# The first weight unit of each layer on unnormed tokens, its banks scaled afterwards

## The edit

The norm weight is applied to the tokens first (`weigh_mix`, in layer 0 after the transposes, in layer 1 right after each residual add), the first unit is multiplied with these tokens, and the norm factor is applied afterwards: to `hn` in place once both tiles of the first unit are done, and to their two banks. VectorE adds seven of the eight tiles of squares, and TensorE multiplies the sum and the last tile with `mean_d` between the two tiles of the first unit. The split of the second unit moves ahead of the root on ScalarE and ahead of the reciprocal on VectorE.

```diff
-                if m >= SQUARES_BEHIND:
-                    add_square(m - SQUARES_BEHIND)
             flip_parameters(0)
-            for m in range(KD - SQUARES_BEHIND, KD):
-                ins = add_square(m)
-            done(ins, "ln_mix", 0)
...
                 for m in range(XBC):
-                    project(("xbc", l, m), l, m, "xbc", lambda k: hn[:, k], KD, normed(m == 0, 16 * l))
+                    project(("xbc", l, m), l, m, "xbc", lambda k: hn[:, k], KD,
+                            (lambda k: pe.wait_ge(weighed, KD * l + k + 1)) if m == 0 else None)
+                    if m == 0:
+                        out = begin("ln_mix", l)
+                        pe.wait_ge(mix_sum, (KD - 2) * (l + 1))
+                        mm(out[:, 0:T], mean_d[:, :], rs[:, 1, :], start=True, stop=False)
+                        pe.wait_ge(sq_ready, 16 * l + KD)
+                        done(mm(out[:, 0:T], mean_d[:, :], sq[:, KD - 1], start=False, stop=True), "ln_mix", l)
...
             for l in range(LAYERS):
+                high_win(l, 0)
                 rms(("ln_mix", l), 0)
...
                     out = filled(kind, l, m)
+                    if kind == "xbc" and m < 2:
+                        act.wait_ge(scaled_ready, 2 * l + m + 1)
...
-                for i in range(WSLOTS - 1):
-                    high_win(l, i)
+                high_win(l, 1)
...
+            def weigh_mix(l, k):
+
+                V.tensor_scalar(hn[:, k, :], xT[:, k, :], col(l, PA, "ln_mix", k), None, ALU.mult).then_inc(weighed, 1)
+
+            def add_mix_square(l, m):
+
+                n = (KD - 2) * l
+                dve.wait_ge(sq_ready, 16 * l + m + 1)
+                if m > 1:
+                    dve.wait_ge(mix_sum, n + m - 1)
+                tt(rs[:, 1, :], sq[:, 0] if m == 1 else rs[:, 1, :], sq[:, m], ALU.add).then_inc(mix_sum, 1)
...
+            link(V.tensor_copy(par[:, 0, 0:PA_ROWS], filled("par", 0)[:, 0:PA_ROWS]))
+            for m in range(KD):
+                evacuated("x", m)
+                weigh_mix(0, m)
+            for m in range(1, KD - 1):
+                add_mix_square(0, m)
             keep_parameters(0)
...
-            def normed(name, l, gain):
-                evacuated(*name)
+            def normed(l):
+
+                evacuated("ln_mix", l)
                 link(V.reciprocal(rs[:, 0, :], rs[:, 0, :]))
+                raw_tiles = [filled("xbc", l, m) for m in range(2)]
                 for k in range(KD):
-                    stt(hn[:, k, :], xT[:, k, :], col(l, PA, gain, k), rs[:, 0, :], ALU.mult, ALU.mult
-                        ).then_inc(hn_ready, 1)
+                    tt(hn[:, k, :], hn[:, k, :], rs[:, 0, :], ALU.mult).then_inc(hn_ready, 1)
+                for out in raw_tiles:
+                    tt(out[:, 0:T], out[:, 0:T], rs[:, 0, :], ALU.mult).then_inc(scaled_ready, 1)
...
             for l in range(LAYERS):
-                normed(("ln_mix", l), l, "ln_mix")
+                low_win(l, 0)
+                normed(l)
                 for k in range(KD):
                     dve.wait_ge(hx_hi_ready, KD * l + k + 1)
                     tt(hx_lo[:, k], hn[:, k], hx_hi[:, k].bitcast(F32), ALU.subtract).then_inc(hx_lo_ready, 1)
-                low_win(l, 0)
...
                             evacd(tt(xT[:, m, :], xT[:, m, :], filled("fd", m)[:, 0:T], ALU.add), "fd", m)
+                            evacuated("fd", m)
+                            weigh_mix(1, m)
                         if i + FSLOTS < len(FFN):
                             low_weights(j + FSLOTS)
+                        if w == "ffn_w_down" and i % 2 and last[1] >= 2:
+                            add_mix_square(1, last[1] - 1)
```

More of the change, by code:

```diff
@@ L56 @@
 PAR_TILES = ((0, 4), (4, 7), (7, 11), (11, 14))
-SQUARES_BEHIND = 3
 PAR_LATE_AT = 5
@@ L516, in trunk @@
         sq_ready = sem("sq_ready")
+        weighed = sem("weighed")
+        mix_sum = sem("mix_sum")
+        scaled_ready = sem("scaled_ready")
         hn_ready = sem("hn_ready")
@@ L1105, in flip_parameters @@
                     done(ins, "par", g)
[L1107 to L1112, removed]
             for m in range(KD):
@@ L1119, in _ @@
                 done(ins, "x", m)
-                if m >= SQUARES_BEHIND:
-                    add_square(m - SQUARES_BEHIND)
             flip_parameters(0)
-            for m in range(KD - SQUARES_BEHIND, KD):
-                ins = add_square(m)
-            done(ins, "ln_mix", 0)
-            pe.wait_ge(consts_ready, 8)
             for l in range(LAYERS):
[L1128 to L1133, removed]
-                for m in range(XBC):
-                    project(("xbc", l, m), l, m, "xbc", lambda k: hn[:, k], KD, normed(m == 0, 16 * l))
+                for m in range(XBC):
+                    project(("xbc", l, m), l, m, "xbc", lambda k: hn[:, k], KD,
[6 more added lines that the diff above has]
+                        done(mm(out[:, 0:T], mean_d[:, :], sq[:, KD - 1], start=False, stop=True), "ln_mix", l)
                     if m == DT_AT:
@@ L1140, in _ @@
                         for k in range(KD):
+                            pe.wait_ge(hn_ready, 16 * l + k + 1)
                             ins = mm(out[0:HEADS, 0:T], w_dt[:, k, :], hn[:, k], start=k == 0, stop=k == KD - 1)
@@ L1145, in _ @@
                     if m == SCAL_AT:
+                        if l == 0:
+                            pe.wait_ge(consts_ready, 8)
                         scalars(l)
@@ L1917, in keep_parameters @@
                     for q, i in enumerate(range(*PAR_TILES[g])):
+                        if l == 0 and i == 0:
+                            continue
                         r = par_rows(i)
```

## What the kernel has to compute

```python
def rmsnorm(x, g):
    xf = x.astype(jnp.float32)
    y = xf * lax.rsqrt(jnp.mean(xf * xf, axis=-1, keepdims=True) + EPS)
    return (y * g.astype(jnp.float32)).astype(x.dtype)
...
        hn = rmsnorm(x, P['ln_mix'][l])
        proj = hn @ P['w_in'][l]
        z, xbc, dt_raw, xl, gate = jnp.split(proj, split_pts, axis=-1)
        y_ssd, cs_new, hs_new = ssd_mixer(z, xbc, dt_raw, cs, hs, P['ssd_conv_w'][l], P['ssd_conv_b'][l],
```

## The kernel as it stood

| | before |
|---|---|
| time, median of 3 runs (lowest to highest) | 1742.88 us (1742.27 to 1743.46) |
| the profiled execution: time, span | 1742.21 us, 1740.5 us |
| TensorE matmuls busy | 1682.8 us, 97% of the span |
| VectorE busy | 1377.1 us, 79% |
| ScalarE busy | 1091.6 us, 63% |
| mean granted TensorE clock | 0.992 of full speed |
| the two norms' reciprocals start at | 20.92 us and 458.02 us |
| TensorE's longest waits near them, both for `hn` | 3.6 us and 3.0 us |

### Profiler output for the unedited kernel

How to read it: one execution, slowest core, us unless ns; L and a number is a source line. 1 busy time by engine, 2 the same in 40 slices (tenths; PEclk the granted TensorE clock), 3 DMA queues, 4 the chain that set the end, 5 groups by cost and what they waited for, 6 DMA issues and landing times.

```text
span 1740.5 us, 24602 instructions
## 1 busy us (share of the span) xinstructions
PE 1682.8 (97%) x9216; PEld 1431.9 (82%) x9216; DVE 1377.1 (79%) x1337; ACT 1091.6 (63%) x1088; POOL 112.4 (6%) x117
## 2 busy tenths in 40 slices
PE   7999999999999999899999999999999999999996
PEld 5977899999897789788788788788788788887885
DVE  5877666664587875788888888988888888888886
ACT  4547544443454754776776776776776777776775
POOL 2054000000105400000000000000000000000000
PEclk9999999999999999999999999999999999999998
DMA  8465455546546544699899899999999998998992
GB/s 257 145 196 182 125 167 169 172 141 180 178 146 199 179 142 156 243 359 354 326 359 353 317 365 347 329 361 324 357 357 321 356 361 319 347 369 305 374 359 106
DMA packets 257162, 465.55 MB, mean 267 GB/s; under 512 B 8492, under 2 KB 108196, under 8 KB 257056
## 3 DMA queue, kind: packets, MB, share of 16 engines
q1 hardware_dynamic: 250736, 443.28, 73.4%
q0 software_dynamic: 6064, 20.19, 3.5%
q10 hardware_dynamic: 288, 1.08, 0.2%
HBM read 453.70 MB, written 11.15 MB: 267 GB/s over the span
## 4 chain that ended last, share of the span: by engine, by line
PE 81%; DVE 10%; ACT 6%; issue 3%; POOL 0%; DVEq 0%; ACTq 0%; POOLq 0%
PE bank L923 79%; DVE arena L1888 3%; PE bank L927 2%; ACT arena L1476 2%; DVE w_lo L1891 1%; ACT w_hi L1476 1%; ACT bank L1476 1%; DVE wring_lo L1891 1%; DVE moe_rows L1888 1%; DVE cs_t L1891 1%; DVE fw_lo L1891 1%; ACT fw_hi L1476 1%; DVE arena L1891 0%; DVE ysb_lo L1888 0%; ACT L1476 0%
## 5 line engine op out<-in xcount | busy, mean ns | idle before, releaser
L1891 DVE TENSOR_TENSOR w_lo<-wring,w_hi 128x2048 fp32r<-128x2048 f32 x336 | 768.4, 2291 | 110.2 <-ACT w_hi L1476 109.4
L1476 ACT ACTIVATE w_hi<-wring 128x2048 fp32r<-128x2048 f32 x336 | 643.8, 1918 | 251.7 <-PE bank L923 251.7
L923 PE MATMUL bank<-w_hi,xg_hi 128*128 128x512 f32 x896 | 358.1, 400 | 13.6 <-DVE w_lo L1891 12.1
L923 PE MATMUL bank<-w_hi,xg_lo 128*128 128x512 f32 x896 | 353.4, 394 | 0.0
L923 PE MATMUL bank<-w_lo,xg_hi 128*128 128x512 f32 x896 | 353.3, 394 | 0.0
L923 PEld LDWEIGHTS bank<-w_hi,xg_hi 128*128 128x128 f32 x896 | 168.7, 188 | 54.2 <-DVE w_lo L1891 13.7
L923 PEld LDWEIGHTS bank<-w_lo,xg_hi 128*128 128x128 f32 x896 | 168.7, 188 | 38.2
L923 PEld LDWEIGHTS bank<-w_hi,xg_lo 128*128 128x128 f32 x896 | 169.0, 189 | 36.5
L1891 DVE TENSOR_TENSOR fw_lo<-wring,fw_hi 128x2048 fp32r<-128x2048 f32 (+1 forms) x54 | 113.1, 2095 | 84.4 <-ACT fw_hi L1476 84.4
L923 PE MATMUL bank<-w_hi,at_hi 128*128 128x512 f32 x448 | 177.7, 397 | 1.8 <-DVE at_lo L1891 1.8
L923 PE MATMUL bank<-w_lo,at_hi 128*128 128x512 f32 x448 | 176.2, 393 | 0.0
(11 more groups left out here) (275 smaller groups left out, 2356.6 us busy)
## 6 DMA issues: line engine op xcount, KB each, us to landing
wring<-in_moe_w_gate SPq DMA_DIRECT2D x112, 1024.0 KB, 5.2
wring<-in_moe_w_up SPq DMA_DIRECT2D x112, 1024.0 KB, 5.4
wring<-in_moe_w_down SPq DMA_DIRECT2D x112, 1024.0 KB, 5.2
wring<-in_w_in SPq DMA_DIRECT2D x36, 1024.0 KB, 5.3
wring<-in_w_out SPq DMA_DIRECT2D x16, 1024.0 KB, 5.1
wring<-in_ffn_w_gate SPq DMA_DIRECT2D x11, 1024.0 KB, 5.4
wring<-in_ffn_w_up SPq DMA_DIRECT2D x11, 1024.0 KB, 5.5
wring<-in_ffn_w_down SPq DMA_DIRECT2D x16, 704.0 KB, 4.5
```

What stands on the lines that cost most here:

```text
L923: return nc.tensor.matmul(out, lhsT, rhs, start=start, stop=stop)
L1476: return nc.scalar.activation(out, in_, fn, **kw)
L1891: return V.tensor_tensor(out, in0, in1, op)
```

## A guess before measuring

The prediction took VectorE's convolution chain, with TensorE ahead of it, as the bound: 4.3 us of slack less 2.3 us gave about 1.7 us in layer 1, 0 in layer 0; 1742.9 - 1.7 = about 1741.2 us, range 1737.5 to 1744.5.

## Measured

The edit hardly moved the run time (-0.37%).

| | before | after |
|---|---|---|
| median time of the runs compared (lowest to highest) | 1742.27 us (1737.96 to 1743.86, 9 runs) | 1736.08 us (1734.65 to 1740.81, 9 runs) |
| ratio, 95% interval | | 0.9963 (0.9952 to 0.9975) |
| profiled execution: time, span | 1742.21, 1740.5 us | 1737.47, 1735.5 us |
| mean granted TensorE clock in it | 0.992 | 0.995 |

What follows compares the result with a forecast made beforehand.

Steps and rivals of the forecast that it cites:

- TensorE's lead: From the fifth convolution on VectorE works without a gap, so TensorE's other lead becomes waiting; if kept in both layers, 1733 us.
- the price of the first unit: Layer 1: first unit takes 9.05 us from 453.8, normed tiles come at 463.8, first convolution some 2.3 us later.
- VectorE's slack: Idle 2.85 us ahead of the third convolution and 1.44 us ahead of the fifth: 4.3 us to absorb the later start.
- TensorE runs ahead of VectorE: Where the change acts, TensorE runs ahead of a VectorE chain; its gain of about 6 us in layer 1 mostly becomes waiting.
- Layer 0: Weights decide: second unit lands near 22 us, normed tiles start 5.9 us later than at 22.76, conv chain even, 0 us.

## Looking back

### Why the prediction was wrong, and where it was right

The prediction was 1741.2 us in a range from 1737.5 to 1744.5 us, most likely within 0.2% of before; measured were 1736.08 us, 0.37% less than before. It held that layer 1 gains 1.7 us, layer 0 nothing, and that TensorE's lead turns into waiting.

**The main cause.** The gain is layer 1's: the change in layer 1 alone measured 0.9961 (0.9948 to 0.9973), in layer 0 alone 1.0005 (0.9996 to 1.0015). The stage of layer 1 from the last feed-forward product to the token transposes went from 59.22 to 54.59 us; with layer 1 alone changed it took 54.58 us, with layer 0 alone changed 59.01 us. About 1.7 us of these 4.6 are TensorE's clock: before, TensorE idled 3.03 us for the norm, and its next products ran at 0.55 of full clock; with that idle time filled by products that nobody uses, and the norm as slow as before, the stage took 57.51 us, and the kernel measured 0.9984 (0.9974 to 0.9994), some 2.8 us. The other 2.9 us come from the new order, in which VectorE's convolution chain no longer stops twice, for 2.85 and 1.64 us, behind TensorE's products and ScalarE's last taps; with the filler it still stopped for 1.31 and 1.65 us.

**The step that failed: the price of the first unit.** In the new order normed tiles come only after both tiles of the layer's first weight unit, so the prediction had VectorE's first convolution start 2.3 us later. It took the unit's 9.05 us over from the trace before, and put the normed tiles 10.05 us behind the last feed-forward product. That row was a unit that began at the lower clock, because of the very wait that the change removes. Afterwards the unit took 2 x 3.72 = 7.44 us, and normed tiles started 8.31 us behind (454.24 to 462.55). With smaller errors (scaling the unit's two banks took 0.77 us, not 0.9), the first convolution was 0.2 us later than before, counted from that last product, not 2.3. With the unit's price put right by 1.6 us, and nothing else, those 2.3 us would have been 0.7.

**VectorE's slack was read rightly, a little short.** Predicted were 4.3 us of idle time to absorb a later start, read from VectorE's gaps of 2.85 us ahead of the third convolution and 1.44 us ahead of the fifth, the latter from layer 0 (in layer 1 it was 1.64 us). From the first to the fifth convolution it took 15.96 us before and about 11.2 us after, which is 4.75 us less. 4.75 less 0.2 is the 4.6 us gained. The prediction's own 4.3 less 2.3 is 2.0 us, rounded down to 1.7 for no good reason.

**That TensorE runs ahead of VectorE was right only from the fifth convolution on.** Ahead of that, the chain of waits of the kernel before runs through TensorE; start, duration, what:

```profile
460.50 18.77 PE bank L923 x96
```

VectorE's two gaps lie in or right behind this piece: there it was VectorE that waited, and what TensorE gained by its earlier start and its clock counted until the gaps were used up.

**That TensorE's lead is not kept whole was right.** TensorE's wait for the convolved tokens in layer 1 was 1.6 us before and is 1.6 us after, and a new wait of 2.2 us for VectorE's convolution stands ahead of it. So VectorE still sets the end of the stage. TensorE began the `dt` products, behind the first unit, 6.8 us earlier, counted from the last feed-forward product (453.75 to 469.47 us before, 454.24 to 463.13 us after), and 4.6 us came through.

**Layer 0 was right in kind.** Weights decide there: the prediction took 12.2 us, the median of the first two loads, for both and had the second unit land near 22 us. After the change TensorE, waiting for the first, began at 17.02 us, and ScalarE, waiting for the second, split it only at 23.91 us. Normed tiles started at 29.99 us instead of the 28.5 predicted, and the transposes came 0.59 us later, where 0 was predicted. The measured time of that half alone shows no difference.

**What the sum did not hold.** The stage of layer 1 is 4.6 of the 6.2 us measured. Another 1.5 us of the profiled difference stand at the beginning of the experts, where the trace before has a spell of 0.50 clock behind a wait of 2.5 us, and the trace after full clock behind one of 2.4 us. The prediction put such spells at nothing, and no experiment ties this one to the change. With fillers in both layers the kernel gained 6.8 us (4.4 to 9.1), though the stage of layer 1 gained only 1.7 us.

The mean granted clock of every execution tells more. On one chip it averaged 0.9917 in 27 executions of the kernel before, and among them 0.001 more of it went with some 1.2 us less time. On the same chip it averaged 0.9940 with layer 1 alone changed and 0.9957 with both fillers, each of which gained 6.8 us. By that slope, and so as an estimate, about 2.7 us of the first gain and 4.7 us of the second go with the clock. Both are more than the 1.7 us of layer 1's first unit, which suggests that spells of the lower clock elsewhere were fewer too. The whole change averaged 0.9954. Whether it makes these other spells rarer, and how, stays open.

**The gain needs the split ahead of the root.** With the second unit's split put back behind the norm and all else changed, the ratio was 1.0002 (0.9988 to 1.0017): TensorE, early at the second unit, then waited 4.27 us for its low part and fell to 0.55 clock behind that wait. The split moved ahead in the kernel before, without the rest, was not tried, nor was the part in which VectorE adds seven of eight squares; what each is worth alone is not shown.

### What to carry to other kernels

A duration read behind an idle TensorE may be one at the lower clock: look at the granted clock of that stretch before the row is used as a price, because a change that takes the wait away takes that cost along. Where TensorE must wait for a short chain, a few useless products in the gap are a quick test of how much of the loss is clock; here they took 0.16% off in one layer without touching the chain. And an engine that is let go earlier needs its next operand earlier too: with the next unit's split left where it was, the gain was gone.

### What the runs showed of the hardware that I had not expected

The same wait is not always followed by the lower clock. Ahead of layer 0's token transposes TensorE waited 3.2 us in the kernel after and in the one with layer 1 alone changed. The next stretch in the first, then in the second:

```profile
80.00:84.00 4.00, 4.00 (x26) 0.67 0.00 0
```

```profile
80.00:84.00 4.00, 4.00 (x37) 1.00 0.21 71
```

The clock fell in one and stayed at 2.4 GHz in the other. The Trainium skill, "TensorE: Matmul & The Clock Gate", section "What's actually happening", says of a kernel's start that the number of products at the lower clock varies from run to run; here the clock varies behind a wait in mid-kernel too, 0.67 against 1.00.

The spread of the times goes with the clock. Of 23 executions of the kernel before on one chip, the three with a mean granted clock of 0.995 took 1738.87 to 1739.07 us, the three with 0.990 1743.58 to 1744.98 us.

The clock also fell where the trace shows no idle TensorE. In the kernel with layer 0 alone changed, the engine counted as busy throughout, with small products of the router and the norm just before and transposes of the tokens from 693.34 us on; columns are the stretch, its length, busy time and records of TensorE, its weight loads, VectorE, ScalarE and GpSimd, then granted clock, DMA share and GB/s:

```profile
690.00:694.00 4.00, 4.00 (x38) 3.92 (x38) 3.02 (x12) 1.29 (x3) 0.59 (x1) 0.96 0.07 23
694.00:697.00 3.00, 3.00 (x16) 3.00 (x16) 0.41 (x4) 2.80 (x6) 0.00 (x0) 0.50 0.39 145
```

In the kernel before, the stretch from 694 to 698 us had full clock.
